# Another load order and division of work behind the first stage, one wide product for the sums of squares, and the first scores read from PSUM

## The edit

Loads: the query and gate weights (`wqo`) 3 to 7 are issued ahead of blocks of w_ada and w_out. Low parts of the values: GpSimd makes 5 and 6, VectorE only 7; the keys' convolutions 0 and 1 run on GpSimd before it waits for the rows. The output gains of the mLSTM gates are multiplied by ScalarE; the squares of the attention output are made by ScalarE straight from PSUM, and its copy is gone. `ada_product` and `ada_sum` are distributed anew. The sum of squares of x2: four products as before, and for the other four blocks one product of 256 columns, with VectorE adding the five tiles. One filler (`keep_clock`) less in front. `route(0)` reads the first pair's scores from PSUM.

```diff
@@ -390,22 +390,22 @@
             ada_load(8)
             wqo_load(0)
             wv_load(0)
+            ada_load(9)
             wqo_load(1)
+            wv_load(1)
             wqo_load(2)
-            wv_load(1)
-            ada_load(9)
             ada_load(10)
-            ada_load(11)
-            wout_load(0)
             wqo_load(3)
             wqo_load(4)
             wv_load(2)
+            wqo_load(5)
+            ada_load(11)
+            wqo_load(6)
+            wout_load(0)
+            wqo_load(7)
+            wv_load(3)
             wout_load(1)
-            wqo_load(5)
-            wqo_load(6)
             wout_load(2)
-            wv_load(3)
-            wqo_load(7)
             wout_load(3)
             block_pair_load(0)
             block_pair_load(2)
@@ -513,11 +513,14 @@
             value_low(1)
             value_low(2)
             conv_keys(0)
+            conv_keys(1)
             value_low(3)
             value_low(4)
+            value_low(5)
             pool.wait_ge(S("rows_ready"), 1)
-            for c in range(1, M_HEADS):
-                conv_keys(c)
+            conv_keys(2)
+            conv_keys(3)
+            value_low(6)
             conv_queries()
 
             pool.wait_ge(S("decay_exp"), 1)
@@ -657,12 +660,12 @@
             own.do(A(rows[:, ROW_MX, :], rows[:, ROW_L, :], ACT.Abs))
             own.do(A(rows[:, ROW_MX, :], rows[:, ROW_MX, :], ACT.Exp, scale=-1.0))
             A(rows[:, ROW_MX, :], rows[:, ROW_MX, :], ACT.Ln, bias=1.0).then_inc(S("soft_f"), 1)
+            conv_taps(1)
             value_high(3)
             value_high(4)
-            conv_taps(1)
             conv_silu(0)
+            value_high(5)
             conv_taps(2)
-            value_high(5)
             conv_silu(1)
             value_high(6)
             conv_taps(3)
@@ -677,8 +680,11 @@
             act.wait_ge(S("tok_tr"), 2)
             for c in range(M_HEADS):
                 ins = A(mo[:, c, :], mo_turned(c), ACT.Sigmoid, bias=cols[:, C_MO + c:C_MO + c + 1])
-                ins.then_inc(S("mo_ready"), 1)
+                own.did(ins)
             conv_silu(3)
+            own.settle()
+            for c in range(M_HEADS):
+                A(mo[:, c, :], mo[:, c, :], ACT.Copy, scale=cols[:, C_OUTM + c:C_OUTM + c + 1]).then_inc(S("mo_ready"), 1)
             act.wait_ge(S("conv_q"), 1)
             A(qc[:, :, :], qtap[:, 0, :, :], ACT.Silu).then_inc(S("q_ready"), 1)
             act.wait_ge(S("decay_arg"), 1)
@@ -720,6 +726,9 @@
             A(hrs[:, :], hrs[:, :], ACT.Sqrt).then_inc(S("heads_root"), 1)
             prob_out(2)
             prob_out(3)
+            act.wait_ge(S("o_dot"), PAIRS)
+            A(att_sq[:, :, :], value_bank[:, 0:PAIRS * A_DH].rearrange("p (a d) -> p a d", a=PAIRS), ACT.Square
+              ).then_inc(S("att_sq"), 1)
             act.wait_ge(S("heads_mean"), 2)
             A(o_rs[:, :], o_rs[:, :], ACT.Sqrt).then_inc(S("heads_root"), 1)
             act.wait_ge(S("ada_mm"), KB)
@@ -730,8 +739,8 @@
             for k in range(KB):
                 act.wait_ge(S("x2_ready"), k + 1)
                 A(x2_sq[:, k, :], x2[:, blocks[k], :], ACT.Square).then_inc(S("x2_sq"), 1)
-            act.wait_ge(S("sq_sum"), 2)
-            A(rstd2[:, :], sum_bank[:, 0:OWN], ACT.Sqrt, scale=1.0 / D, bias=eps[:, :]).then_inc(S("root"), 1)
+            act.wait_ge(S("x2_sum"), 1)
+            A(rstd2[:, :], rstd2[:, :], ACT.Sqrt, scale=1.0 / D, bias=eps[:, :]).then_inc(S("root"), 1)
 
             def queries_out(p):
                 act.wait_ge(S("q_dot"), p + 1)
@@ -760,7 +769,6 @@
                 own.settle()
                 act.sem_inc(S("end_out"), 1)
 
-            scores_out(0)
             end_out(0, h2_tok)
             queries_out(1)
             scores_out(1)
@@ -965,16 +973,14 @@
                                         op1=ALU.max))
             own.do(V.tensor_tensor(rows[:, ROW_B, OWN0:], rows[:, ROW_B, OWN0:], rows[:, ROW_MX, OWN0:], ALU.add))
             dve.sem_inc(S("rows_ready"), 1)
-            value_low(5)
             best_keys(1)
-            value_low(6)
-            value_low(7)
             dve.wait_ge(S("qo_done"), KB)
             own.do(V.tensor_tensor(zq[:, :, :], mq_bank[:, 0:M_HEADS * WIN].rearrange("p (c t) -> p c t", c=M_HEADS),
                                    cols[:, C_MQ:C_MQ + M_HEADS].unsqueeze(2).broadcast_to([P, M_HEADS, WIN]), ALU.add))
             before = zq[:, :, 0:WIN - OWN]
             V.tensor_tensor(before, before, valid[:, WIN0:OWN0].unsqueeze(1).broadcast_to([P, M_HEADS, WIN - OWN]), ALU.mult
                             ).then_inc(S("zq_ready"), 1)
+            value_low(7)
             dve.wait_ge(S("wcol"), 3)
             dve.wait_ge(S("k_ready"), M_HEADS - 1)
             four = [P, NT, M_HEADS, OWN]
@@ -1010,11 +1016,7 @@
             masked(3)
             ada_sum(24)
             ada_sum(25)
-            dve.wait_ge(S("mo_ready"), M_HEADS)
             four_tiles = [P, 4, OWN]
-            own.do(V.tensor_tensor(mo[:, :, :], mo[:, :, :], cols[:, C_OUTM:C_OUTM + 4].unsqueeze(2).broadcast_to(four_tiles),
-                                   ALU.mult))
-
             ada_sum(26)
             for b in range(2):
                 dve.wait_ge(S("num_out"), b + 1)
@@ -1042,26 +1044,24 @@
                             ).then_inc(S("hm_ready"), 1)
             doubled = [P, 4, 2, OWN]
             by_tile = lambda b: b[:, 0:256].rearrange("p (a t) -> p a t", a=4)
+            dve.wait_ge(S("mo_ready"), M_HEADS)
             dve.wait_ge(S("hm_tr"), 1)
             V.tensor_tensor(cat[:, 0:4, :], by_tile(hm_bank), mo[:, :, :], ALU.mult).then_inc(S("cat"), 1)
             ada_sum(27)
-            dve.wait_ge(S("o_dot"), PAIRS)
             heads_o = value_bank[:, 0:PAIRS * A_DH].rearrange("p (a d) -> p a d", a=PAIRS)
-            own.do(V.tensor_copy(att[:, :, :], heads_o))
-            own.do(V.tensor_tensor(att_sq[:, :, :], att[:, :, :], att[:, :, :], ALU.mult))
+            dve.wait_ge(S("att_sq"), 1)
             own.do(V.reduce_sum(o_rs[:, :], att_sq[:, :, :], AX.X))
             V.scalar_tensor_tensor(out=o_rs[:, :], in0=o_rs[:, :], scalar=1.0 / A_DH, in1=s_sum[:, :], op0=ALU.mult,
                                    op1=ALU.add).then_inc(S("heads_mean"), 1)
             dve.wait_ge(S("heads_root"), 2)
             own.do(V.reciprocal(o_rs[:, :], o_rs[:, :]))
-            V.tensor_tensor(att[:, :, :], att[:, :, :], o_rs[:, :].unsqueeze(2).broadcast_to(three), ALU.mult
+            V.tensor_tensor(att[:, :, :], heads_o, o_rs[:, :].unsqueeze(2).broadcast_to(three), ALU.mult
                             ).then_inc(S("att_ready"), 1)
-            for n in range(21, 24):
-                ada_sum(n)
+            ada_sum(21)
             dve.wait_ge(S("att_tr"), 1)
             V.tensor_tensor(cat[:, 4:8, :], by_tile(att_bank),
                             cols[:, C_OUTA:C_OUTA + 4].unsqueeze(2).broadcast_to(four_tiles), ALU.mult).then_inc(S("cat"), 1)
-            for n in range(28, 32):
+            for n in (22, 23, 28, 29, 30, 31):
                 ada_sum(n)
             dve.wait_ge(S("ada_used"), ADA_DVE + KB)
             own.did(V.tensor_tensor(g1[:, :], ada_acc[:, ADA_G1:ADA_DVE], cols[:, C_G1:C_G1 + KB], ALU.add))
@@ -1087,6 +1087,8 @@
                 amp = amp2[:, :].rearrange("p (a k) -> p a k", a=2)[:, :, 2 * b:2 * b + 2]
                 V.tensor_tensor(four(x2_amp[:, :, :]), four(x2[:, :, :]), amp.unsqueeze(3).broadcast_to([P, 2, 2, OWN]),
                                 ALU.mult).then_inc(S("amp_ready"), 1)
+            dve.wait_ge(S("sq_sum"), 2)
+            V.reduce_sum(rstd2[:, :], sum_bank[:, 0:5 * OWN].rearrange("p (a t) -> p t a", t=OWN), AX.X).then_inc(S("x2_sum"), 1)
             dve.wait_ge(S("root"), 2)
             own.do(V.reciprocal(rstd2[:, :], rstd2[:, :]))
             def peer_input(b):
@@ -1152,12 +1154,17 @@
 
             def route(p):
 
-                dve.wait_ge(S("s_out"), p + 1)
-                s = lambda a: s12[:, p, a, :]
+                if p:
+                    dve.wait_ge(S("s_out"), p + 1)
+                s = lambda a: s12[:, p, a, :] if p else key_bank[a][:, 0:N_KEYS]
                 for k in range(2):
                     src = s if k == 0 else (lambda a: s12_cut[:, a, :])
                     b = lambda a: best[:, a, 8 * k:8 * k + 8]
+                    if p == 0 and k == 0:
+                        dve.wait_ge(S("keys_dot"), 1)
                     own.did(V.max(b(0), src(0)))
+                    if p == 0 and k == 0:
+                        dve.wait_ge(S("keys_dot"), 2)
                     own.did(V.max(b(1), src(1)))
                     own.settle(1)
                     own.did(V.max_index(best_u[:, 0, 8 * k:8 * k + 8], b(0), src(0)))
@@ -1173,6 +1180,8 @@
                         for a in range(2):
                             own.did(V.match_replace(s12_cut[:, a, :], b(a), s(a), TAKEN))
                         own.settle()
+                        if p == 0:
```

(25 more changed lines are left out.)

## The program it belongs to

```
ada = silu(c) @ w_ada + b_ada;  sh1, sc1, g1, sh2, sc2, g2 = split(ada, 6)
h = rmsnorm(x, norm1_g) * (1 + sc1) + sh1
mq, mk, mv, mo, mi, mf, aq, ak, av, iq, ik, iw = split(h @ w_in + b_in)
mq, mk = silu(causal_conv(concat(mq, mk), conv_qk))
hm = headnorm(mlstm(mq, mk, mv, mi, mf), out_norm_m) * sigmoid(mo)
ha = headnorm(sparse_attention(aq, ak, av, iq, ik, iw), out_norm_a)   # top 128 keys of a query
x2 = x + g1 * (concat(hm, ha) @ w_out)
h2 = rmsnorm(x2, norm2_g) * (1 + sc2) + sh2
q = (h2 @ w_peer_q) as 8 heads x 2 x 64;  s = q . sub_keys            # 128 keys a side
16 experts a head = top 16 of s1[i] + s2[j], i and j out of the top 16 of each side
y = sum over 128 experts of softmax(score) * gelu(u_e . h2) * v_e     # u, v: 16384 x 1024
out = rmsnorm(x2 + g2 * y, final_g)
```

## The kernel as it stood

| | before |
| --- | --- |
| median of 3 (lowest to highest) | 375.56 us (374.39 to 377.67) |
| the profiled execution's own time | 376.68 us |
| its span, slowest core; all cores | 374.5 us; 369.6 to 374.5 us |
| mean granted TensorE clock of the cores | 0.836 to 0.846 |
| busy: TensorE, VectorE, ScalarE, GpSimd | 272.9, 243.5, 147.8, 105.8 us |
| DMA | 117.55 MB, mean 314 GB/s |
| first expert gather on GpSimd | 156.36 us after the span's start |

### One profiled run, no edit

The page is one execution under the profiler, slowest core; times in us unless marked ns, Lnnn a source line. Parts: engine busy times, 40 slices in busy tenths (PEclk is TensorE's granted clock), DMA queues, the critical chain, the costliest instruction groups (busy, mean ns, idle before and its releaser), DMA issues.

```text
span 374.5 us, 4452 instructions; the slowest of 8 cores (369.6 to 374.5 us)
## 1 busy us (share of the span) xinstructions
PE 272.9 (73%) x1488; PEld 169.1 (45%) x1488; DVE 243.5 (65%) x568; ACT 147.8 (39%) x372; POOL 105.8 (28%) x111
## 2 busy tenths in 40 slices
PE   6799899987998979996446876097662555657554
PEld 2666465666786746884233332063220332223232
DVE  2688896799799788884883446953439734333353
ACT  1732333794776522245252323332322522222233
POOL 2000000272683000176415344055332263340000
PEclk9999999998999999997858589779655585556996
DMA  7999999999999999699999999999999999999980
GB/s 169 314 340 332 337 335 327 340 329 349 294 312 340 318 341 320 245 275 298 336 330 334 332 340 332 340 333 333 326 331 338 336 317 338 328 340 334 325 285 33
DMA packets 18330, 117.55 MB, mean 314 GB/s; under 512 B 2178, under 2 KB 2178, under 8 KB 6530
## 3 DMA queue, kind: packets, MB, share of 16 engines
q0 software_dynamic: 9648, 67.11, 53.9%
q1 hardware_dynamic: 8514, 50.08, 40.9%
q10 hardware_dynamic: 146, 0.07, 0.1%
HBM read 117.00 MB, written 0.26 MB: 313 GB/s over the span
## 4 chain that ended last, share of the span: by engine, by line
DMA 56%; PE 20%; DVE 13%; issue 4%; ACT 3%; POOL 2%; SPq 1%; POOLq 0%; DVEq 0%; ACTq 0%
DMA ring<-in_experts,expert 19%; DMA ring_more<-in_experts,expert 8%; DMA ring<-in_experts,half_row 8%; DMA ada_wide<-in_ada 5%; PE bank L1593 5%; DMA ada_early<-in_ada 5%; DMA wa_raw<-in_w_a 4%; DMA ada_raw<-in_ada 4%; DMA wqo_raw<-in_w_qo 3%; PE bank L1228 2%; POOL ring L542 2%; PE bank L1229 1%; PE bank L1296 1%; PE bank L1230 1%; DVE ada_raw L821 1%
## 5 line engine op out<-in xcount | busy, mean ns | idle before, releaser
L1593 PE MATMUL bank<-ring,diag 128*64 128x256 f32 x352 | 68.1, 530 | 50.0 <-ACT diag L790 47.9
L1196 DVE CUSTOM_DVE_ANT_0 dot_junk<-ring,h_tok 128x1024 f32<-128x1024 f32 x44 | 53.4, 1224 | 59.3 <-DMA ring<-in_experts,expert 56.1
L1593 PEld LDWEIGHTS bank<-ring,diag 128*64 128x64 f32 x352 | 35.9, 187 | 86.3 <-issue 83.1
L542 POOL DMA_INDIRECT ring<-in_experts,expert x41 | 46.1, 1125 | 100.3 <-PE bank L1593 57.3
L1593 PE MATMUL bank<-ring_more,diag 128*64 128x256 f32 x160 | 32.4, 526 | 29.3 <-ACT diag L790 29.3
L786 ACT ACTIVATE gelu<-dots 128x1 f32<-128x1 f32 x64 | 12.9, 201 | 93.7 <-DVE dots L1196 93.5
L1196 DVE CUSTOM_DVE_ANT_0 dot_junk<-ring_more,h_tok 128x1024 f32<-128x1024 f32 x20 | 24.3, 1224 | 29.8 <-DMA ring_more<-in_experts,expert 29.6
L1593 PEld LDWEIGHTS bank<-ring_more,diag 128*64 128x64 f32 x160 | 15.8, 182 | 45.8 <-issue 44.3
L542 POOL DMA_INDIRECT ring_more<-in_experts,expert x20 | 22.2, 1109 | 36.7 <-PE bank L1593 34.9
L500 POOL TENSOR_TENSOR wv_lo<-wv_raw,wv_hi 128x512 fp32r<-128x512 f32 x5 | 7.2, 1452 | 76.1 <-DVE score L922 69.0
L790 ACT ACTIVATE diag<-half_sum,coef 128x64 f32<-128x64 f32 x64 | 22.3, 348 | 13.3 <-PE bank L1593 11.6
(11 more groups left out here) (300 smaller groups left out, 515.6 us busy)
## 6 DMA issues: line engine op xcount, KB each, us to landing
wa_raw<-in_w_a SPq DMA_DIRECT2D x8, 896.0 KB, 14.8
ada_raw<-in_ada SPq DMA_DIRECT2D x6, 1024.0 KB, 17.6
ada_early<-in_ada SPq DMA_DIRECT2D x6, 1024.0 KB, 19.6
wqo_raw<-in_w_qo SPq DMA_DIRECT2D x8, 512.0 KB, 14.3
wout<-in_wout SPq DMA_DIRECT2D x4, 1024.0 KB, 13.3
ada_side<-in_ada SPq DMA_DIRECT2D x4, 1024.0 KB, 16.2
wq<-in_wq SPq DMA_DIRECT2D x4, 1024.0 KB, 17.5
wg<-in_g SPq DMA_DIRECT2D x4, 1024.0 KB
```

Of the source, the lines that this page charges most:

```text
L542: pool.indirect_dma_start(out=ring_slot(n), out_offset=None, in_=experts, in_offset=bass.IndirectOffsetOnAxis(ap=expert[:, pair, k:k + 1], ...
L1196: V.tensor_tensor_reduce(out=dot_junk[:, n % 2, :], in0=ring_slot(n)[:, 0:D], in1=h2_tok[:, :], scale=1.0, scalar=0.0, op0=ALU.mult, op1=A ...
L1593: ins = mm(y_bank[k][below(half), 0:D // 4], diag[:, n % 2, :], v[:, c], start=(n == 0), stop=(n == SLOTS - 1))
```

## On the chip

Slower: a run takes 1.0% more time than it did.

The changed kernel took 379.70 us (median of 12 executions, 377.89 to 381.70) against 375.99 us for the kernel before on the same chip (374.39 to 378.07): a ratio of 1.0104, 95% interval 1.0083 to 1.0125. It is 1% slower; 373.5 us was forecast. Some executions of any kernel are some per cent slower, with a lower clock on one die of the chip, and as the ratios leave them out they are not always the quotient of the medians beside them (for the run with five idle products, 1.0035 against 1.0049).

What follows compares the result with a forecast made beforehand. The prediction took a chain of work over a full DMA queue, then 64 gathers, to bound the kernel. Savings of 0.5 + 0.45 + 0.4 + 0.6, about 2.0 us, before the first gather gave 373.5 us, range 371.0 to 376.0.

Steps and rivals of the forecast that it cites:

- The early value products run into VectorE's wait for the chunk, and count 0: Ahead of 129 us: value products made earlier only meet VectorE's wait for a chunk of w_ada; gain 0 us.
- the 0.73 at 88 to 94 us: Granted TensorE clock in an early stretch before the change, cited as example of a fall when TensorE idles.
- The chunk lands when it did, since DMA is saturated and the megabytes ahead are the same: At 129 us: the awaited w_ada chunk, 20.11 us in the queue, arrives no earlier or later in either load order.
- The strongest way to slower is a fall of the clock from less filler ahead of x2, 377.5 us: Before x2: TensorE idles, squares, queries and keys double at half rate, +4 us; slower by over 1% had chance 0.05.
- Behind the chunk 2.0 us are saved: From 129 us to first gather: 0.5 + 0.45 + 0.4 + 0.6, about 2.0 us, gather at 154.4 instead of 156.4 us.
- The attention part: Attention output before x2: its copy goes and its square moves to ScalarE, saving 0.5 us of vector work.
- squares and filler: Squares of x2: four square products become one, saving 0.45 us; one clock filler less saves 0.4 us.
- reading the scores from PSUM: Before the first gather: ScalarE's copy of the scores leaves, VectorE's first maximum waits for one bank only; 0.6 us.
- Moving sums of w_ada behind `cat` saves nothing, as x2 needs them all: Before x2: the projection starts some 2.3 us earlier, but VectorE's sums ran back to back until 145.5 us; no gain.
- The end moves with the first gather: Gather stage: 64 gathers on full DMA follow the first, so the end comes earlier by the same about 2.0 us.

## Looking back

### Why the prediction was wrong

The main cause, outright: TensorE was left standing and lost half its clock. With the new load order it finishes its value products earlier (the sixth of eight at 106.7 instead of 108.8 us on the slowest cores), and two products of w_ada (0.9 us at full clock) were moved from before its next wait to behind it. But what it needs next, the normalised mLSTM output `hm`, comes from VectorE, which stands at a chunk of w_ada, and this chunk came later, not earlier. TensorE stood still 4.0 us there instead of 0.4 on the mean of the cores, and its granted clock fell from 1.00 to 0.50 on seven of eight cores instead of one. The way from `hm` to x2, the output of the mixing part, took 16.5 us instead of 13.7 on the mean and 17.7 on the slowest core. The late chunk added 1.0 us on the mean. With the load order of before put back alone the kernel took 1.000 of the time of the kernel before instead of 1.010; with five idle products in the standstill and the new order kept it took 1.0035. Both were measured on another chip than the 1.010, each beside the kernel before.

- *The early value products run into VectorE's wait for the chunk, and count 0.* This is the step that failed. They did run into the wait, but an earlier arrival was not free: it turned into a standstill, and the standstill into a halved clock, worth 4.0 us from `hm` to x2 on the slowest core and 2.85 on the mean. The wait itself and its place were read rightly; who else would stand in it was not asked. The profile of before had the sign: one core of eight already lost the clock behind a standstill of 1.75 us, and the 0.73 at 88 to 94 us that the forecast cites followed 3.34 us in which TensorE had stood for a load, until 86.2 us.
- *The chunk lands when it did, since DMA is saturated and the megabytes ahead are the same.* Wrong by 1.0 us on the mean of the cores and 1.65 us between the slowest. On one chip it was 2.0 us between the changed kernel with fillers and the changed kernel with the old load order. From 60 to 100 us these two moved 309 and 329 GB/s on the mean of the cores, at DMA shares of 0.96 and 0.99, so in part the queue had holes. Not only, though: the changed kernel moved 310 GB/s at a share of 0.98 and the kernel before 324 at 0.97, so a busy queue isn't one at full rate. With the new load order alone in the old kernel it was 322 GB/s, and the chunk was not late. Why these transfers were slower was not settled.
- *The strongest way to slower is a fall of the clock from less filler ahead of x2, 377.5 us.* That a standstill can cost the clock was right and stood in the forecast at too low a chance, but it was looked for in one place only. In the changed kernel the clock fell some 15 us earlier, for another reason than less filler. In the place named TensorE did stand 0.99 us on every core of the changed kernel, and the clock held on all eight. It fell there on one core of eight in each of three variants (with the five idle products, with the old load order, and with the two w_ada products put back) and cost these cores 3.3 to 4.2 us (the last of them had been at 0.81 just before).
- *Behind the chunk 2.0 us are saved.* Measured where the clock held: 1.13 us (chunk to gather 26.14 us on the one core of the changed kernel that kept it, instead of 27.27 us on the slowest core before). The attention part gave 0.25 instead of 0.5, squares and filler 0.7 instead of 0.85, and reading the scores from PSUM 0.2 instead of 0.6. The last is the largest miss: TensorE had the scores at 158.9 us, but VectorE was still making the second half of its own input, which the chain of after shows: its first maximum starts at 159.3, right when the 0.69 us of `h2d` that began at 158.6 end. ScalarE's copy had mostly been hidden behind the same work.
- *Moving sums of w_ada behind `cat` saves nothing, as x2 needs them all.* That held, but the move was not free. In the changed kernel VectorE ran six of them back to back from 144.3 to 151.2 us, after it had stood 2.59 us for the slowed TensorE, and x2 followed. In the kernel before three of these sums filled that time, and TensorE had 1.75 us of waits to lose. With the new load order alone in the kernel before, a core at half clock for some 7 us came 1.4 us late to x2; with the new division of work a core at half clock as long came 3.2 us late.
- *The end moves with the first gather.* This held on the mean: gather to end 216.0 us before and 215.1 us after. On the slowest cores it was 218.1 and 216.3 us, so of the 4.8 us between their first gathers 2.9 were left at the end.

With the old load order and the second filler ahead of the squares back, the clock fell on no core in either place and the kernel took 370.18 us, 0.35% or 1.3 us less than the kernel before on that chip. That is what the other savings were worth when nothing starved.

The Trainium skill says in "TensorE: Matmul & The Clock Gate", Part 1, that "the default state is throttled, and activity releases the throttle". These traces agree: the granted clock went to 0.50 behind each of the 12 standstills of 3 us or more ahead of `hm`, in the four profiles that have such. The same section has it that the moment of the change differs between runs of one kernel, as its monitor runs freely. The trace agrees in kind, and shows no cause: two cores with the same standstill of 0.98 us and products 0.02 us apart got 1.00 and 0.50.

### What to carry to other kernels

Before an engine is fed earlier, follow it to its next wait: if that one is pinned by something else, the time gained becomes idle time, and on TensorE idle time can cost more than was gained (here 2.1 us earlier, then 4.0 us lost). Before work is moved behind a wait, look at what it filled: slack taken away costs nothing until an engine slows down. With eight cores, a fall of the clock that strikes one core in eight by chance sets the time, so look at the granted clock by core and stretch, and give TensorE something to do where the new order opens a gap. When an engine takes over a read to save a copy, check that it isn't busy until the copy would have been done anyway.

### What the runs showed of the hardware

- No single length of standstill decided over the clock. Ahead of `hm` it fell behind 1.29, 1.61, 1.63 and 1.75 us and held behind 1.70 and 2.13 us; behind each of the 20 standstills of 2.25 us or more it fell. Ahead of the squares of x2 one core fell and another held behind 0.98 us.
- A fall ahead of the mLSTM output cost 3.0 to 4.2 us up to x2 on the seven cores of the changed kernel that met it (against the 13.41 us of the eighth), and nothing on the one core of the kernel before, whose 1.75 us of waits for VectorE took it up.
- With the same loads in another order the DMA engines moved 309 instead of 329 GB/s over 40 us, at shares of 0.96 and 0.99. Between the changed kernel and the one before the share was 0.98 and 0.97 and the rate 310 and 324 GB/s.
